# VectorE makes all weight remainders and adds the key masks in the middle of a decoder block

### What is the reference?

```
h = rmsnorm(x, norm_pre_w)                       # x: (1, 1024, 2048) f32
dq, dk, dv, gq, gk, gv, g_lr, mq, gate = split(h @ w_in)
a = dilated_attention(dq, dk, dv, rel_bias)      # 12 heads of 64: logits + bias table, masked
o_gla = gla_attention(gq, gk, gv, ...)           # 4 heads, chunked gated linear attention
o_mem = memory_attention(mq, rmsnorm(mem) @ w_mem_kv)
y = (concat(a, o_gla, o_mem) * silu(gate)) @ w_out
out = x + rmsnorm(y, norm_post_w)
```

### What does the change do?

The remainders of all units from `dv0` to four units behind the last of `dk5` are made by VectorE. The addition of the mask to the tables moves from GpSimd (steps 14 of `dv2` and 13 of each section of second keys) to VectorE, at step 15, ahead of the section's evacuation. GpSimd keeps issuing the tables' transfers.

```diff
 BY_DVE = [name in ("q0", "mt") or i % 2 == 1 and name[0] == "w" or name in GATES and (i % 4 == 1 or u - 1 in DV_ENDS)
-          or u > END["dk5"] + AHEAD and u % 2 == 1 for u, (name, i) in enumerate(UNITS)]
+          or FIRST["dv0"] <= u <= END["dk5"] + AHEAD or u > END["dk5"] + AHEAD and u % 2 == 1 for u, (name, i) in enumerate(UNITS)]
...
-            def mask_tables(g):      # GpSimd
-
-                for hd in range(2):
-                    pool.wait_ge(tab_landed[hd], 32 * (g + 1))
-                    pool.tensor_tensor(tab[:, hd, :], tab[:, hd, :], pad[:, :], ALU.add).then_inc(tab_ready, 1)
-
...
-                    if name == "dv2" and k == 14:
-                        pool.wait_ge(pad_in, 16)
-                        mask_tables(0)
...
                         if k == 6:
                             load_tables(ATT_IN[name][1] + 1)
-                        if k == 13:
-                            mask_tables(ATT_IN[name][1] + 1)
...
+            def mask_tables(g):      # VectorE
+
+                for hd in range(2):
+                    dve.wait_ge(tab_landed[hd], 32 * (g + 1))
+                    if g > 0:
+                        dve.wait_ge(negmax_done, N_MEM + 2 * (g - 1) + hd + 1)
+                    dve.tensor_tensor(tab[:, hd, :], tab[:, hd, :], pad[:, :], ALU.add).then_inc(tab_ready, 1)
+
...
                     if att_step(u, k):
                         attention(*att_step(u, k))
+                    if name == "dv2" and k == 15:
+                        dve.wait_ge(pad_in, 16)
+                        mask_tables(0)
+                    if name in ATT_IN and ATT_IN[name][0] == "dil" and k == 15 and ATT_IN[name][1] < PAIR5:
+                        mask_tables(ATT_IN[name][1] + 1)
                 if (name, i) in O_COPIES:
                     evac(O_COPIES[name, i])
                 if u + 1 == END[name] and name in SEC_NO and name[0] != "o":
                     evac(name)
```

### What did one profiled run look like?

How to read it: one execution, slowest core, us unless ns; L and a number is a source line. 1 busy time by engine, 2 the same in 40 slices (tenths; PEclk the granted TensorE clock), 3 DMA queues, 4 the chain that set the end, 5 groups by cost and what they waited for, 6 DMA issues and landing times.

```text
span 652.9 us, 10584 instructions; the slowest of 8 cores (648.0 to 652.9 us)
## 1 busy us (share of the span) xinstructions
PE 630.0 (96%) x3866; PEld 557.6 (85%) x3866; DVE 287.2 (44%) x517; ACT 360.3 (55%) x691; POOL 388.4 (59%) x332
## 2 busy tenths in 40 slices
PE   7999999999989999999999999999989999999794
PEld 7888988888978888888899989899979989899573
DVE  3999545444792222222402322311334344343787
ACT  6888255764954455444544645546474444434574
POOL 2443427637656666555566566577696585685473
PEclk9999999999999999999999999999999999999898
DMA  8988533543464777777766767646757443456781
GB/s 243 283 252 242 147 106 93 167 127 109 120 169 129 201 196 201 201 197 184 204 177 168 210 174 203 199 133 171 197 155 188 128 125 111 140 144 209 198 268 64
DMA packets 65878, 113.18 MB, mean 173 GB/s; under 512 B 12087, under 2 KB 18423, under 8 KB 65828
## 3 DMA queue, kind: packets, MB, share of 16 engines
q1 hardware_dynamic: 63136, 106.95, 59.1%
q0 software_dynamic: 2000, 4.79, 2.8%
q10 hardware_dynamic: 692, 0.78, 0.4%
HBM read 111.39 MB, written 6.99 MB: 181 GB/s over the span
## 4 chain that ended last, share of the span: by engine, by line
PE 83%; DVE 7%; ACT 4%; issue 2%; POOL 2%; DMA 2%; SPq 0%; DVEq 0%; ACTq 0%; POOLq 0%
PE ps L1574 28%; PE ps L1496 5%; PE ps L1502 5%; PE ps L1499 5%; PE ps L1523 4%; PE ps L1472 4%; PE ps L1470 4%; PE ps L1471 4%; PE ps L1524 4%; PE ps L1525 4%; PE ps L1637 2%; PE ps L1706 1%; ACT w_hi L727 1%; PE ps L1715 1%; DVE at_lo L1322 1%
## 5 line engine op out<-in xcount | busy, mean ns | idle before, releaser
L650 POOL TENSOR_TENSOR w_lo<-w_raw,w_hi 128x512 fp32r<-128x512 f32 x236 | 310.4, 1336 | 193.4 <-ACT w_hi L727 191.6
L727 ACT ACTIVATE w_hi<-w_raw 128x512 fp32r<-128x512 f32 (+1 forms) x314 | 188.4, 622 | 144.5 <-PE ps L1574 40.9
L1574 PE MATMUL ps<-hTa_hi,w_hi 128*128 128x352 f32 (+1 forms) x352 | 92.6, 344 | 0.4 <-POOL w_lo L650 0.4
L1059 DVE TENSOR_TENSOR w_lo<-w_raw,w_hi 128x512 fp32r<-128x512 f32 x62 | 53.4, 866 | 80.7 <-ACT w_hi L727 80.1
L1574 PE MATMUL ps<-hTa_lo,w_hi 128*128 128x352 f32 (+1 forms) x352 | 87.4, 329 | 0.0
L1574 PE MATMUL ps<-hTa_hi,w_lo 128*128 128x352 f32 (+1 forms) x320 | 79.2, 329 | 0.0
L1523 PE MATMUL ps<-w_hi,hTa_hi 128*128 128x256 f32 x240 | 68.5, 285 | 0.8 <-POOL w_lo L650 0.5
L1524 PE MATMUL ps<-w_lo,hTa_hi 128*128 128x256 f32 x240 | 67.0, 279 | 0.0
L1525 PE MATMUL ps<-w_hi,hTa_lo 128*128 128x256 f32 x240 | 66.9, 279 | 0.0
L1574 PEld LDWEIGHTS ps<-hTa_hi,w_hi 128*128 128x128 f32 x352 | 57.5, 189 | 6.9 <-issue 3.5
L1574 PEld LDWEIGHTS ps<-hTa_lo,w_hi 128*128 128x128 f32 x352 | 57.9, 188 | 0.0
(11 more groups left out here) (263 smaller groups left out, 1265.1 us busy)
## 6 DMA issues: line engine op xcount, KB each, us to landing
w_raw<-in_w_units SPq DMA_DIRECT2D x274, 256.0 KB, 4.0
w_raw<-in_x_units SPq DMA_DIRECT2D x32, 256.0 KB, 3.8
xta<-in_x_t SPq DMA_DIRECT2D x15, 384.0 KB, 5.9
bias_tables<-bias_rows SPq DMA_DIRECT2D x24, 160.0 KB, 4.2
over_v<-in_w_units SPq DMA_DIRECT2D x14, 256.0 KB, 4.8
w_raw<-in_w_units SPq DMA_DIRECT2D x16, 192.0 KB, 6.0
tab<-bias_tables POOLq DMA_DIRECT2D x12, 256.0 KB, 4.1
xtb<-in_x_t SPq DMA_DIRECT2D x16, 128.0 KB, 6.8
```

The lines of the kernel that those rows point to most:

```text
L650: pool.tensor_tensor(low(u), raw(u), r32(w_hi[:, u % PARTS, :]), ALU.subtract).then_inc(lo_pool, 1)
L727: act.activation(dst[:, 0:n], src[:, 0:n], ACT.Copy).then_inc(hi_done, 1)
L1574: mm = pe.matmul(out_, wt, (thi, tlo)[part], start=first and n == 0 and opens, stop=final and n == len(passes) - 1 and closes)
```

### How fast was the old version?

| | before |
|---|---|
| time, median of 3 | 653.47 us (653.24 to 653.75) |
| the profiled execution's own time | 654.71 us |
| its span, slowest core | 652.9 us |
| spans of the 8 cores | 648.0 to 652.9 us |
| TensorE busy | 630.0 us, 96% |
| VectorE busy | 287.2 us, 44% |
| ScalarE busy | 360.3 us, 55% |
| GpSimd busy | 388.4 us, 59% |
| share of the chain that ended last | TensorE 83%, VectorE 7%, ScalarE 4%, GpSimd 2% |

### Faster or slower?

Run time went up by 1.7%.

The kernel takes 664.48 us after the change (median of 5 runs, 662.98 to 666.87) against 653.47 us before (5 runs beside them, 653.24 to 654.75): 1.0171 times as long, interval 1.0144 to 1.0197.

A forecast was written before the change was run, and what follows sets the result against it. TensorE was taken to bound the kernel where the change acts. Late remainders of 9.5 us (second keys) and 3.4 us (first values), 13 us less about 1 us of small waits, gave 666 us, between 659 and 671; slower 90%.

The forecast's parts named there:

- Little to win, at most 2 to 3 us: First values to last second keys: TensorE busy almost without a gap, longest wait for GpSimd's remainder 2.0 us; gain 2-3 us.
- VectorE has the time: Same stretch: VectorE, busy about a quarter, can take about one remainder a unit and ten table additions, but in program order.
- First two sections of values: Remainder behind the evacuation ready at 425.45 against TensorE's start at 423.76: 1.7 us late, twice, 3.4 us.
- Ends of second keys: Additions, evacuation, then remainder ready at 506.1: 2.1 us late, some perhaps hidden, so 1.9 us, five times, 9.5 us.
- Third section of values: At this section's end, the wait already there stays or grows by 0.5 us.
- The sum, 12 us net: Whole kernel: waits of 13 us less about 1 us of small waits that go; 666 us.
- GpSimd's silence shortens VectorE's operations: Strongest opposite case: remainders still arrive in time and the 2.0 us wait goes, 651.5 us; faster given 5%.

### Why was the prediction right, and where its terms were off?

The prediction was 666 us (659 to 671); 664.48 us was measured.

The main cause of the slowdown is the place of one remainder (`w_lo`, which TensorE waits for before it starts a unit of weights) in VectorE's queue. VectorE works in program order; the remainder that TensorE needs 2.8 us after a section's end stood behind that section's evacuation, and in the five sections of second keys the evacuation stood behind 1.7 us of mask additions. TensorE then stood still for 1.3 to 2.2 us at each of the eight section ends. With the rest of that stretch it was idle 11.3 us more than before, where the spans of the compared cores differ by 11.5 us. With exactly the same work on VectorE, but that one remainder made inside the evacuation, the slowdown fell from 1.71% to 0.28% (on another chip; on cores at the usual clock the spans grew by 1.3 us instead of 10.0 us). With the remainders on VectorE and the additions left on GpSimd, the waits for a remainder behind the second keys went and those behind the values stayed. The Trainium skill says the same in PSUM — Partial Sum Buffer, Engine vs sequencer instructions: the queues of ScalarE, VectorE and GpSimd are strictly first in, first out. By that rule, the trace agrees: at the end of a section of second keys VectorE runs additions, evacuation and remainders in program order, from 504.13 us on with one gap of 0.19 us, while TensorE waits 1.28 us for the first remainder.

Point by point:

- Little to win, at most 2 to 3 us: the trace bears it out. On an undisturbed core of the kernel before, all of TensorE's waits of 0.3 us or more for GpSimd in the stretch sum to 0.85 us, on the slowest core to 2.5 us.
- VectorE has the time, being busy "about a quarter" of the stretch, and gets ten table additions: both read too low. It was busy 77.9 of 230 us before, a third, and there are twelve additions; the two that were left out stand at the end of the third section of values. There VectorE makes them while it would wait for ScalarE in any case, and TensorE's wait is 2.25 us with them on VectorE or on GpSimd.
- First two sections of values, where the remainder stands behind the evacuation, 1.7 us each: right, 1.72 and 1.67 us, though 0.48 us of the first was there before.
- Ends of second keys, 1.9 us five times, 9.5 us: the mechanism was right and the size too large. Measured were 1.26, 1.49, 1.28, 1.26 and 1.28 us, 6.6 us, of which 0.69 us behind the last was there before. The evacuation itself took 2.1 us, about as the prediction had it. But the additions start as soon as the last head is done, 0.2 us before the section's end, and cover the 0.36 us in which VectorE used to wait for TensorE; and two of them in a row take 1.68 us, not 1.8. The prediction allowed only 0.2 us for such hiding.
- Third section of values, "the wait that is already there stays or grows by 0.5 us": this step failed. The 2.0 us wait of the weight loads before belongs to the one core that was read; of the others, six have 0.5 us there and one 0.9 us, and TensorE itself is idle 0.37 us on the fastest core. After the change TensorE waits 2.2 us on every core, so the term is 1.9 us on most of them. It is the same mechanism as behind the other values, which the prediction did not apply here, and the wait is longer since the evacuation, in which VectorE waits for ScalarE for 0.68 and 0.89 us, ends 1.6 us after TensorE wants the unit, against 1.0 us at the second section of values (core 2).
- The sum, 12 us net, came close to the 11.3 us measured partly by luck: the term of the second keys was 2.9 us too large, that of the third section of values 1.4 to 1.9 us too small, and 0.7 us came at a later wait, for a product of the gates, that was in no term.
- GpSimd's silence shortens VectorE's operations: right in direction. Between 375 and 605 us on core 2 a remainder of VectorE takes 689 ns on average (106 of them), against 1002 ns before (13). It was far from enough to bring the remainders in time.

The two parts of the change do not add up simply. The masks moved alone measured 1.0007 times the time before, the remainders moved alone 1.0115, both 1.0171; as growth of the mean span of cores at the usual clock, 0.7, 6.9 and 10.0 us. The mask additions cost much only when something that TensorE wants soon stands behind them, and left on GpSimd beside VectorE's remainders they cost something as well, by stretching these. The experiments ran on a chip where the kernel before is 1.6% slower, so these ratios carry across the chips only as far as their intervals (0.2 to 0.4% either side) let them.

### What carries over to other kernels?

An engine that is idle for half of a stretch can still be the one that is late: ask of every operation moved to an in-order queue what stands ahead of it there, and how long after its inputs TensorE wants it. Where work is made a fixed number of units ahead, count that distance in microseconds of the shortest units: four units were 2.8 us here, while the evacuation of values ended 3.8 us after its section, and that of the second keys, behind the table additions, 3.3 us after. Placing an operation is a trade with whatever comes behind it, as the masks showed, which cost next to nothing when moved alone, but went with waits of 1.3 to 1.5 us a section ahead of a remainder, and of 0.95 us ahead of the queries' remainder.

### What did the runs show of the hardware?

- VectorE's subtractions with both inputs in SBUF got longer beside GpSimd's work. With the masks left on GpSimd, a remainder beside a mask addition of 1.71 us took 2.56 us, against 0.69 us with GpSimd silent. The keys' remainders of 352 columns took 1.30 and 1.62 us in the kernel before (the first is the row below) and 0.53 and 0.52 us after the change. Operations with one input in PSUM did not change: between 375 and 605 us `pT_lo` of 512 columns took 692 ns on average before and after, and the pieces of the values' evacuation 478 ns. The Trainium skill names it in SBUF — State Buffer, Who interferes with whom: a VectorE instruction with two SBUF inputs contends with a GpSimd instruction that reads SBUF, and the shared port pair is an exclusive lock. By that rule, the trace agrees: the 2.56 us are 0.16 us more than the GpSimd operation's 1.71 us plus 0.69 us. VectorE's had started 0.29 us earlier by the profile and still was the longer one, so the row does not show that the later of the two waits.

```profile
502.52 1.30 DVE L1195 TENSOR_TENSOR kT_lo<-kTn,kT_hi 128x352 fp32r<-128x352 f32 x1 [0.19 <-ACT kT_hi L823]
```

- So moving work off GpSimd takes less of VectorE than its busy time suggests: 176 us less there was 70 us more on VectorE. A remainder took 1.34 us on GpSimd and 0.69 us on VectorE.
- TensorE's granted clock fell behind the 2.2 us wait on cores 0 to 3, all of one die (to 0.53 to 0.61 over the 3 us in which it went on), and on none of cores 4 to 7, which had the same wait. The rows show windows of 3 us, for core 2 after the change and then for core 5 of the same execution (the columns are the stretch, its length, the busy time of PE, PEld, DVE, ACT and POOL, the granted clock, and the share and rate of DMA):

```profile
478.00:481.00 3.00, 2.69 (x9) 2.45 (x10) 3.00 (x6) 1.04 (x2) 0.00 (x0) 0.61 0.62 212
481.00:484.00 3.00, 3.00 (x17) 2.71 (x17) 0.56 (x2) 2.26 (x4) 0.00 (x0) 0.82 0.21 71
```

```profile
478.00:481.00 3.00, 3.00 (x18) 2.80 (x19) 3.00 (x6) 2.16 (x4) 0.00 (x0) 1.00 0.69 236
481.00:484.00 3.00, 3.00 (x20) 2.52 (x19) 1.30 (x6) 2.71 (x4) 0.00 (x0) 1.00 0.06 20
```

  Part of the time core 2 was at the lower level of 1.2 GHz, and it was back at full speed from 484 us on. It was 0.4 us behind core 5 when both went on after the wait (478.31 and 477.91 us) and 1.95 us behind at the next section (508.58 and 506.63 us), so the fall goes with some 1.5 us. Why it comes on one die and not on the other was not settled, and the windows were read in one execution. On core 1, the slowest, ScalarE also waited 3.1 us for a weight transfer a little later, and TensorE 2.45 us for ScalarE; that core, 2.9 us late already before the first of the waits, ended at 665.1 us where the others ended at 659 to 661 us.
